# Prompt attention with two score banks by turns, and the next step's scores and maximum ahead of this step's normalisation

## What was changed

Scores of even steps go to bank 5 and of odd steps to bank 6; the transposes of step i go to the bank that held scores i, once the exponential of step i has read them. Scores i+1 are issued ahead of transposes i, the maximum of step i+1 ahead of normalisation i, and the exponential of step i+1 ahead of the copy of the probabilities of step i. The constant products wait for the exponential of step i, and write to its bank. The copy of the finished latents (latents_kept) moves from the exponential to the copy of the probabilities.

```diff
--- before.py
+++ after.py
@@ -829,6 +829,9 @@
             def step_cols(i):
                 qt, hs = steps[i]
                 return len(hs) * P * (qt + 1)
+
+            def step_bank(i):
+                return B_M + i % 2
             with nc.Block() as block:
                 @block.sync
                 def _(e):
@@ -1044,11 +1047,11 @@
                     def scores(i):
                         qt, hs = steps[i]
                         nk = P * (qt + 1)
-                        if i:
-                            e.wait_ge(s_p, i)
+                        if i >= 2:
+                            e.wait_ge(s_ptk, i - 1)
                         qc = slice(qt * P, (qt + 1) * P)
                         for j, h in enumerate(hs):
-                            dst = ps[:, B_M, j * nk:(j + 1) * nk]
+                            dst = ps[:, step_bank(i), j * nk:(j + 1) * nk]
                             pe.matmul(dst, qlat[:, h, qc], ckvT[:, 0:nk], start=True, stop=False)
                             if j:
                                 e.wait_ge(s_rr, ROPES_BEFORE[i] + j)
@@ -1057,12 +1060,12 @@
                             last.then_inc(s_rr if j + 1 < len(hs) else s_s, 1)
 
                     def probs_across(i):
-                        if i:
-                            e.wait_ge(s_ptk, i)
-                        constant_products(B_M + 1, 6 if 0 < i < 5 else 3)
+                        e.wait_ge(s_p, i + 1)
+                        constant_products(step_bank(i), 6 if 0 < i < 5 else 3)
                         e.wait_ge(s_pn, i + 1)
                         for k in range(step_cols(i) // P):
-                            last = pe.transpose(ps[:, B_M + 1, k * P:(k + 1) * P], Pp[:, i % 2, k * P:(k + 1) * P], ident)
+                            last = pe.transpose(ps[:, step_bank(i), k * P:(k + 1) * P], Pp[:, i % 2, k * P:(k + 1) * P],
+                                                ident)
                         last.then_inc(s_pt, 1)
 
                     def latents(i):
@@ -1103,38 +1106,38 @@
                     latent_tokens()
                     scores(0)
                     outputs(1)
+                    scores(1)
                     probs_across(0)
-                    scores(1)
                     latents(0)
                     tokens_and_scores(3)
+                    scores(2)
                     probs_across(1)
-                    scores(2)
                     latents(1)
                     outputs(2)
+                    scores(3)
                     probs_across(2)
-                    scores(3)
                     latents(2)
                     tokens_and_scores(4)
+                    scores(4)
                     probs_across(3)
-                    scores(4)
                     latents(3)
                     outputs(3)
+                    scores(5)
                     probs_across(4)
-                    scores(5)
                     latents(4)
                     outputs(4)
                     final_state()
                     decay_columns()
                     states_across(0)
+                    scores(6)
                     probs_across(5)
-                    scores(6)
                     latents(5)
                     for b in range(NSEQ):
                         if b + 1 < NSEQ:
                             states_across(b + 1)
                         if b % 2 == 0:
+                            scores(7 + b // 2)
                             probs_across(6 + b // 2)
-                            scores(7 + b // 2)
                         state_outputs(b)
                         if b == 3:
                             sums_of_squares(0)
@@ -1310,7 +1313,7 @@
                     def step_max(i):
                         qt, hs = steps[i]
                         nk, s0, n = P * (qt + 1), 4 * qt + hs[0], len(hs)
-                        S3 = ps[:, B_M, 0:n * nk].rearrange("p (h k) -> p h k", h=n)
+                        S3 = ps[:, step_bank(i), 0:n * nk].rearrange("p (h k) -> p h k", h=n)
                         e.wait_ge(s_s, i + 1)
                         dve.tensor_tensor(S3[:, :, qt * P:nk], S3[:, :, qt * P:nk],
                                           C("trineg").unsqueeze(1).to_broadcast([P, n, P]), ALU.add).then_inc(s_mk, 1)
@@ -1359,36 +1362,34 @@
                     step_max(0)
                     output(1)
                     next_state(1)
+                    step_max(1)
                     step_normed(0)
                     decayed_scores(2)
-                    step_max(1)
                     weighted_tokens(3)
+                    step_max(2)
                     step_normed(1)
-                    step_max(2)
                     output(2)
                     next_state(2)
+                    step_max(3)
                     step_normed(2)
                     decayed_scores(3)
-                    step_max(3)
                     weighted_tokens(4)
+                    step_max(4)
                     step_normed(3)
-                    step_max(4)
                     output(3)
                     next_state(3)
+                    step_max(5)
                     step_normed(4)
                     decayed_scores(4)
                     decay_spread()
-                    step_max(5)
                     gated(0)
-                    step_normed(5)
-                    for i in range(6, 9):
+                    for i in range(6, 10):
                         step_max(i)
-                        step_normed(i)
-                    step_max(9)
+                        step_normed(i - 1)
                     e.wait_ge(s_dck, 1)
                     updated(0)
+                    step_max(10)
                     step_normed(9)
-                    step_max(10)
                     updated(1)
                     updated(2)
                     updated(3)
@@ -1521,13 +1522,11 @@
                         if i >= 2:
                             e.wait_ge(s_pt, i - 1)
                         if n == 1:
-                            act.activation(Pp[:, i % 2, 0:nk], ps[:, B_M, 0:nk], ACT.Exp, bias=stat[:, 1, s0:s0 + 1],
+                            act.activation(Pp[:, i % 2, 0:nk], ps[:, step_bank(i), 0:nk], ACT.Exp, bias=stat[:, 1, s0:s0 + 1],
                                            scale=SCALE_MLA, accum_out=stat[:, 2, s0:s0 + 1]).then_inc(s_p, 1)
                         else:
-                            act.activation(Pp[:, i % 2, 0:n * nk], ps[:, B_M, 0:n * nk], ACT.Exp, scale=SCALE_MLA
+                            act.activation(Pp[:, i % 2, 0:n * nk], ps[:, step_bank(i), 0:n * nk], ACT.Exp, scale=SCALE_MLA
                                            ).then_inc(s_p, 1)
-                        if i - 1 in LAST_OF:
-                            latents_kept(LAST_OF[i - 1], i - 1)
 
                     def latents_kept(qt, i):
                         e.wait_ge(s_pv, i + 1)
@@ -1538,10 +1537,12 @@
 
                     def probs_kept(i):
                         qt, hs = steps[i]
+                        if i - 1 in LAST_OF:
+                            latents_kept(LAST_OF[i - 1], i - 1)
                         e.wait_ge(s_pt, i + 1)
                         if i >= 2:
                             e.wait_ge(s_pv, i - 1)
-                        act.activation(PTs[:, i % 2, 0:step_cols(i)], ps[:, B_M + 1, 0:step_cols(i)], ACT.Copy
+                        act.activation(PTs[:, i % 2, 0:step_cols(i)], ps[:, step_bank(i), 0:step_cols(i)], ACT.Copy
                                        ).then_inc(s_ptk, 1)
                         if hs[0] == 0 and qt:
                             values_kept(qt - 1)
@@ -1568,38 +1569,38 @@
                     step_exps(0)
                     sample_blocks()
                     new_keys()
+                    step_exps(1)
                     probs_kept(0)
-                    step_exps(1)
                     ssd_tile(3)
+                    step_exps(2)
                     probs_kept(1)
-                    step_exps(2)
+                    step_exps(3)
                     probs_kept(2)
-                    step_exps(3)
                     ssd_tile(4)
+                    step_exps(4)
                     probs_kept(3)
-                    step_exps(4)
+                    step_exps(5)
                     probs_kept(4)
-                    step_exps(5)
                     final_state()
                     state_kept(0)
+                    step_exps(6)
                     probs_kept(5)
-                    step_exps(6)
                     state_kept(1)
+                    step_exps(7)
                     probs_kept(6)
                     squares(0)
-                    step_exps(7)
                     state_kept(2)
                     state_kept(3)
+                    step_exps(8)
                     probs_kept(7)
-                    step_exps(8)
                     state_kept(4)
                     factors(0)
+                    step_exps(9)
```

(3 more changed lines are left out.)

## What the kernel has to compute

```python
def block(inp):                       # 128 queries at a time, q_pos = 0..511
    ql, qr, qp = inp
    s = jnp.einsum("bqhr,bkr->bhqk", ql, kv) + jnp.einsum("bqhd,bkd->bhqk", qr, kr)
    s = s.astype(jnp.float32) * MLA_SCALE
    s = jnp.where(k_pos[None, None, None, :] <= qp[None, None, :, None], s, -jnp.inf)
    p = jax.nn.softmax(s, axis=-1).astype(kv.dtype)
    return jnp.einsum("bhqk,bkr->bqhr", p, kv)
```

## Baseline

| what | before |
|---|---|
| median of 3 runs | 2193.84 us (2190.51 to 2194.75) |
| profiled execution: time, span | 2189.16 us, 2187.4 us |
| TensorE matmul busy, share of span | 2041.9 us, 93% |
| VectorE / ScalarE / GpSimd busy | 44% / 36% / 31% |
| attention steps of the first layer | about 250 to 342 us of the span |
| VectorE, maximum of one single-head step of 512 keys, first operation to last | 319.08 to 320.34 us |
| VectorE, normalisation of the same step | 321.19 to 321.92 us |
| TensorE granted clock, 250 to 280 / 280 to 310 / 310 to 340 us | 0.93 / 0.87 / 0.96 |

### Its profile

One profiled execution on the slowest core, in us unless ns is written; L12 is line 12 of the kernel. 1 busy time (PEld: TensorE's weight loads), 2 busy tenths in 40 slices (PEclk: granted clock), 3 DMA queues, 4 the chain that ended last, 5 costly groups with the idle time before them and its releaser, 6 DMA issues. The chain is left out here.

```text
span 2187.4 us, 40459 instructions
## 1 busy us (share of the span) xinstructions
PE 2041.9 (93%) x17061; PEld 1854.2 (85%) x17061; DVE 958.6 (44%) x1490; ACT 785.2 (36%) x1459; POOL 675.9 (31%) x364
## 2 busy tenths in 40 slices
PE   5999899997899999999999988989969999999997
PEld 4998675785889999999989966668768999999996
DVE  4432543753243333355436045376432433334555
ACT  4433323444243222233354242344423332223434
POOL 0341101530323333344323311035213233434441
PEclk8999896998899999999999999879979999999999
DMA  5231002444211232232042210044422112322321
GB/s 166 78 68 42 7 6 69 168 136 142 73 58 59 78 104 89 77 101 87 30 131 78 30 48 1 6 164 140 152 83 87 59 58 91 102 77 77 110 68 42
DMA packets 178786, 177.21 MB, mean 81 GB/s; under 512 B 51098, under 2 KB 159298, under 8 KB 174368
## 3 DMA queue, kind: packets, MB, share of 16 engines
q1 hardware_dynamic: 171364, 132.58, 19.8%
q0 software_dynamic: 7168, 41.95, 5.4%
q10 hardware_dynamic: 100, 0.46, 0.1%
HBM read 166.11 MB, written 8.86 MB: 80 GB/s over the span
## 5 line engine op out<-in xcount | busy, mean ns | idle before, releaser
L315 POOL TENSOR_TENSOR w_low<-ring,w_high 128x1024 fp32r<-128x1024 f32 x120 | 290.5, 2421 | 596.8 <-ACT w_high L311 487.2
L311 ACT ACTIVATE w_high<-ring 128x1024 fp32r<-128x1024 f32 x166 | 175.2, 1056 | 479.4 <-PE ps L334 394.5
L334 PE MATMUL ps<-x_high,w_high 128*128 128x272 f32 x1408 | 291.7, 289 | 0.0
L334 PE MATMUL ps<-x_low,w_high 128*128 128x272 f32 x1408 | 289.5, 287 | 0.0
L334 PE MATMUL ps<-x_high,w_low 128*128 128x272 f32 x1408 | 288.6, 287 | 0.0
L2620 PE MATMUL ps<-hidden_part,w_high 128*128 128x272 f32 x1408 | 234.5, 288 | 3.8 <-DVE xT L2892 3.8
L334 PEld LDWEIGHTS ps<-x_low,w_high 128*128 128x128 f32 x1408 | 221.0, 188 | 0.0
L334 PEld LDWEIGHTS ps<-x_high,w_low 128*128 128x128 f32 x1408 | 220.4, 188 | 0.0
L334 PEld LDWEIGHTS ps<-x_high,w_high 128*128 128x128 f32 x1408 | 219.7, 188 | 0.0
L2620 PEld LDWEIGHTS ps<-hidden_part,w_high 128*128 128x128 f32 x1408 | 198.5, 188 | 5.1 <-DVE xT L2892 3.9
L2857 DVE TENSOR_SCALAR arena<-arena,parb 128x560 f32<-128x560 f32 x44 | 84.4, 1918 | 255.3 <-ACT arena L2747 255.3
(11 more groups left out here) (439 smaller groups left out, 3814.9 us busy)
## 6 DMA issues: line engine op xcount, KB each, us to landing
ring<-in_ffn_w_up SPq DMA_DIRECT2D x44, 1024.0 KB, 5.6
ring<-in_ffn_w_down SPq DMA_DIRECT2D x20, 1024.0 KB, 5.1
ring<-in_w_in SPq DMA_DIRECT2D x18, 1024.0 KB, 5.3
ring<-in_w_out SPq DMA_DIRECT2D x8, 1024.0 KB, 5.3
ring<-in_ple_w_gate SPq DMA_DIRECT2D x8, 1024.0 KB, 5.2
big<-in_state_ssm SPq DMA_DIRECT2D x16, 256.0 KB, 4.5
out_ssm_sample<-big SPq DMA_DIRECT2D x4, 1024.0 KB
arena<-in_x_prompt SPq DMA_DIRECT2D x1, 2048.0 KB
```

What stands on the lines that cost most here:

```text
L311: act.activation(wh[:, i % 2], ring[:, n % RING, :, c0:c0 + P], ACT.Copy).then_inc(s_high, 1)
L315: pool.tensor_tensor(low[:, i % 2], ring[:, n % RING, :, c0:c0 + P], wh[:, i % 2].bitcast(F32), ALU.subtract).then_inc(s_low, 1)
L334: last = pe.matmul(ps[:, b + h, 0:HALF], w[:, i % 2, k, :], x[:, k, h * HALF:(h + 1) * HALF], start=(k == 0 and x is x_high and w is wh), ...
```

## On the chip

The edit cost 0.75% of the run time.

The changed kernel took 2207.48 us (median of 5, 2205.61 to 2211.32); the kernel before took 2190.51 us beside it (median of 5, 2186.85 to 2194.75). The ratio is 1.0075, with a 95% interval of 1.0056 to 1.0094: 17 us slower. The profiled execution took 2208.44 us.

The account below looks back on a forecast made before the run. TensorE was taken to set the pace, with fills and waits for VectorE before the transposes. About +0.6 us in six steps and +0.5 us in later ones were taken as +8 us in two layers: 2202 us, range 2188 to 2212 us.

Parts of the forecast that it names:

- The normalisation behind the next maximum: First six steps: transposes start about 3.8 us behind the next scores, against 4.0 us of fill and wait; little won.
- The copy uncovered: First six steps: scores no longer cover ScalarE's 0.60 us copy of the probabilities, so latents wait some 0.8 us.
- The later single-head steps: Transposes there: maximum plus normalisation, about 2.0 us behind the scores, against a fill of 1.46 us; +0.5 us a step.
- The sum: Ten steps at about +0.5 us: +4 to +5 us a layer, +8 to +10 us in two; +8 us taken.
- The other side: Waits before the first six transposes go, copy hidden: about 6 us a layer less, 2182 us; faster by over 0.2%: 0.19.

## Review

### Why the prediction was right in its mechanism and half as large as the result

The forecast was 2202 us, 8 us more than before; the kernel took 2207.5 us, and beside it the kernel before 2190.5 us, so it was 17 us slower. The main cause is the new order of the work on VectorE and on ScalarE, behind which TensorE waits: some 12 of the 17 us. The rest is TensorE's granted clock, for which the forecast had no term. The two are told apart by counting each span at full clock (span times mean granted clock, an estimate): the kernel before comes to 2057.0 us, the changed kernel to 2068.3 and 2069.1 us in two measurements. The attention steps alone come to some 102 and 108 us in each of the two layers.

**The normalisation behind the next maximum: right at the first two steps, and in the sum.** The forecast worked out step 1 and took it for the first six: transposes of step i would start about 3.8 us behind the scores of step i+1, where fill and wait had been 4.0 us, so that nothing is won by issuing the scores early. In the trace of the changed kernel step 1 has a fill of 2.86 us and a wait of 1.40 us behind it, and step 0 waits 2.13 us instead of 1.64 us. In the trace VectorE begins the maximum of step 2 at 276.79 us, as the scores of step 2 end, and comes to the normalisation of step 1 only at 278.63 us. At steps 2 and 4 the waits of 0.53 and 1.84 us did go (0.03 and 0.17 us are left). Over the first six steps that is about 1 us less a layer, which is what the forecast's 0.2 us a step makes; with the later steps, the waits in front of the transposes rose from 10.5 to 12.5 us in both layers.

**The copy uncovered: right.** The latents now follow the transposes directly and wait for ScalarE's copy of the probabilities. The forecast was 0.8 us in each of the first six steps. The trace shows 0.58 to 0.69 us of idle time, and the sum over both layers went from 1.4 to 8.9 us. This is the larger of the two terms.

**The later single-head steps: right.** The forecast was 0.5 us a step, since maximum and normalisation no longer fit under the fill; steps 6 to 9 waited 0.42 to 0.84 us each, step 7 of the first layer, from which the forecast was worked out, 0.84 us.

**The sum: taken too low.** Its own terms, 0.6 us in six steps and 0.5 us in four, make 5.6 us a layer and 11 us in two; the forecast wrote 4 to 5 us a layer and took 8 us. The waits that it named went from 11.9 to 21.4 us, 9.5 us more, and the steps counted at full clock cost some 12 us. That 11 comes so near to 12 is partly luck: another wait of 3.0 us went away, so that TensorE's idle time among the attention steps rose by 6.6 us in both layers, and the other 6 us stand in the profile as busy time, for which the forecast had no term.

**Which part of the change it is.** With VectorE's and ScalarE's order put back and only TensorE's scores left ahead of its transposes, the waits were 9.2 us and the kernel took 2181.3 us, beside 2191.8 us of the kernel before; at full clock 2056.6 us. So the waits differ by 12.2 us and the time at full clock by 12 us from those of the changed kernel, and all that is different is the order on VectorE and ScalarE. With the two banks by turns alone the kernel took 2185.9 us (2060.3 us at full clock). Neither engine's order can be undone by itself. With VectorE's alone put back the waits moved to the copy, 21.6 us, and the kernel took 2211.3 us; with ScalarE's alone put back the waits stayed at 21.4 us and it took 2202.0 us.

**What the sum left out: the clock.** It priced the same work at the same clock on both sides. In both traced executions of the changed kernel TensorE's clock stayed at half for 17.1 us in each layer (the long fall), ahead of the first changed instruction of the layer; in the kernel before it was back after 3.4 or 6.8 us. The query products that run there took 9.5 us instead of 5.2 us, and in the first trace the first scores came 6.1 and 7.3 us later in the stage. Elsewhere the changed kernel had the better clock, so that of the 17 us only some 5 are the clock's. With seven constant products put into the 3.5 us wait where the clock falls, the kernel before took 2188.0 us and the changed one 2193.1 us: 5.1 us apart instead of 14 to 17 us. That doesn't make 5.1 us the price of the change: at full clock the filled kernels are still 13.4 us apart (2056.9 and 2070.3 us), and the changed one now has the better clock (0.945 against 0.941).

**What stays open.** Why the changed kernel had that long fall in four of four traced layers and the kernel before in none of four. In the first layer no changed instruction has run by then, and the kernel with the banks alone, without any reordering, had it too, in one layer of two. With VectorE's order put back it came in two layers of two, with ScalarE's put back and with TensorE's order alone in none of two each. The Trainium skill (TensorE: Matmul & The Clock Gate, "The HAM clock gate") says that the activity monitor's window runs freely and isn't reset when a kernel starts. That agrees with the same instructions meeting full clock in one layer and half clock in the other of the kernel with the banks alone; no run here shows the monitor itself, and that chance alone gave four of four is not shown. Nor is it shown why the clock inside the attention steps differs from kernel to kernel.

**The other side.** The strongest way to a faster kernel was named as transposes that no longer wait and a copy that is hidden, with a time of 2182 us. TensorE's order alone took 2181.3 us, and its transposes wait 0.3 us; it needed VectorE to keep its old order. But the number agrees by luck: the copy is not hidden (8.9 us of waits), all waits fell by 2.7 us only, and at full clock nothing was won (2056.6 against 2057.0 us). The gain is the clock, which the forecast had not in its sum.

### What to carry to other kernels

When a step's producer is moved ahead of the last step's consumer, move it on the engine that has time to cover, and look at the order on every engine behind it: the same move on VectorE put the awaited normalisation behind work that depends on the newest scores. Look also at what the moved piece used to cover; here the scores had hidden a copy of 0.6 us in each of the first six steps. And when two versions are a few microseconds apart, compare the granted clock of the whole span before the edit is blamed or praised. Here span times granted clock gave another picture than the time: a version measured 11 us faster was no faster by it, and two versions measured 5 us apart were 13 us apart.

### What was not expected of the hardware

A wait of 3.5 us, the same in all traces without the fill, came with a stretch at half clock that lasted 3.4, 6.8 or 17.1 us. During the long one TensorE was busy for 16.2 of 17.0 us and still ran at 0.50:

```profile
208.30:225.30 17.00, 16.17 (x47) 10.54 (x48) 9.96 (x23) 2.03 (x3) 2.49 (x2) 0.50 0.00 1
```

Seven constant products, 3.2 us in all, put into that wait were worth 4 us to one kernel and 13 us to the other.
